# Norms taken into the products of attention, tables moved to GpSimd, and a reordered opening

**Profiler page.** How to read it: one execution, slowest core, us unless ns; L and a number is a source line. 1 busy time by engine, 2 the same in 40 slices (tenths; PEclk the granted TensorE clock), 3 DMA queues, 4 the chain that set the end, 5 groups by cost and what they waited for, 6 DMA issues and landing times. The chain is left out here.

```text
span 2929.1 us, 37611 instructions
## 1 busy us (share of the span) xinstructions
PE 2601.7 (89%) x13581; PEld 2117.6 (72%) x13582; DVE 1915.5 (65%) x2368; ACT 1515.6 (52%) x1875; POOL 90.4 (3%) x115
## 2 busy tenths in 40 slices
PE   6889887997869698998978879998998999999998
PEld 5678765776765486887757657777887777777777
DVE  4555545796668544555455459885454889888888
ACT  3544335443221343444444347774443777777776
POOL 0000011000143000000100000000000000000000
PEclk9999988998887898999989879999998999999999
DMA  8346512455200541464414239995554899999996
GB/s 276 133 153 191 164 58 94 144 179 164 68 2 1 201 158 58 159 198 147 144 40 147 72 115 365 327 361 188 183 182 152 313 319 348 330 357 330 358 328 225
DMA packets 333583, 566.24 MB, mean 193 GB/s; under 512 B 21929, under 2 KB 126712, under 8 KB 333080
## 3 DMA queue, kind: packets, MB, share of 16 engines
q1 hardware_dynamic: 333464, 564.59, 56.9%
HBM read 561.19 MB, written 6.50 MB: 194 GB/s over the span
## 5 line engine op out<-in xcount | busy, mean ns | idle before, releaser
L1240 DVE TENSOR_TENSOR weights_split<-ring,weights_split 128x1024 fp32r<-128x1024 f32 x676 | 819.3, 1224 | 266.5 <-ACT weights_split L1235 229.2
L1315 PE MATMUL ps<-weights_split,expert_split 128*128 128x512 f32 x3864 | 914.6, 394 | 25.9 <-DVE expert_split L1411 17.7
L1235 ACT ACTIVATE weights_split<-ring 128x1024 fp32r<-128x1024 f32 x676 | 715.3, 1061 | 353.1 <-PE ps L1315 341.8
L1315 PEld LDWEIGHTS ps<-weights_split,expert_split 128*128 128x128 f32 x3864 | 722.3, 189 | 193.2 <-DVE weights_split L1240 38.2
L289 DVE TENSOR_TENSOR weights_split<-ring,weights_split 128x2048 fp32r<-128x2048 f32 x182 | 413.4, 2272 | 418.0 <-ACT weights_split L280 417.4
L280 ACT ACTIVATE weights_split<-ring 128x2048 fp32r<-128x2048 f32 x182 | 345.0, 1896 | 436.4 <-PE ps L460 259.0
L459 PE MATMUL ps<-normed_split,weights_split 128*128 128x512 f32 x1248 | 446.4, 400 | 25.5 <-PEq L342 25.1
L460 PE MATMUL ps<-normed_split,weights_split 128*128 128x256 f32 x1248 | 353.7, 283 | 0.0
L459 PEld LDWEIGHTS ps<-normed_split,weights_split 128*128 128x128 f32 x1248 | 239.6, 192 | 82.1 <-issue 27.5
L365 PE MATMUL ps<-weights_split,hidden_split 128*128 128x512 f32 x1032 | 244.4, 393 | 17.4 <-DVE weights_split L289 9.3
L460 PEld LDWEIGHTS ps<-normed_split,weights_split 128*128 128x128 f32 x1248 | 239.9, 192 | 1.4
(11 more groups left out here) (393 smaller groups left out, 2339.0 us busy)
## 6 DMA issues: line engine op xcount, KB each, us to landing
ring<-moe_w_gate SPq DMA_DIRECT2D x112, 1024.0 KB, 5.2
ring<-moe_w_up SPq DMA_DIRECT2D x112, 1024.0 KB, 5.3
ring<-moe_w_down SPq DMA_DIRECT2D x112, 1024.0 KB, 5.2
ring<-mlp_w_up SPq DMA_DIRECT2D x32, 1024.0 KB, 5.5
ring<-mlp_w_down SPq DMA_DIRECT2D x32, 1024.0 KB, 5.0
ring<-xa_w_kv SPq DMA_DIRECT2D x16, 1024.0 KB, 5.2
ring<-moba_w_qkv SPq DMA_DIRECT2D x12, 1024.0 KB, 12.2
ring<-da_w_qkv SPq DMA_DIRECT2D x12, 1024.0 KB, 5.2
```

The costliest lines, as they stand in the source:

```text
L1235: nc.scalar.activation(split_piece(p, 0), ring_piece(p), ACT.Copy).then_inc(high.sem, 1)
L1240: nc.vector.tensor_tensor(split_piece(p, 1), ring_piece(p), split_piece(p, 0).bitcast(F32), ALU.subtract)\
L1315: last = nc.tensor.matmul(ps[:, banks[half][tt], :], stationary(s, k, tt), split_piece(p, i)[:, kk * NW:(kk + 1) * NW], start=(opens and n ...
```

**Starting point.**

| what | value |
|---|---|
| median of three runs | 2938.03 us |
| profiled execution, its own time | 2930.94 us |
| its span in the profile | 2929.1 us |
| TensorE (PE) matmul busy | 2601.7 us (89%) |
| VectorE (DVE) busy | 1915.5 us (65%) |
| ScalarE (ACT) busy | 1515.6 us (52%) |
| GpSimd (POOL) busy | 90.4 us (3%) |
| mean granted clock of TensorE | 0.937 |
| one chunk of the second MLP, late, without tables (683.16 to 694.16) | 11.0 us |

**Computes.**

```python
def rms_norm_2(x, gain):
    xf = x.astype(F32)
    y = xf * lax.rsqrt(jnp.mean(xf * xf, axis=-1, keepdims=True) + NORM_EPS)
    return (y * gain.astype(F32)).astype(x.dtype)

def memory_cross_attention(h, mem_n, w_q, w_kv, q_gain, k_gain, w_o):
    b, t, _ = h.shape
    m = mem_n.shape[1]
    q = rms_norm_2((h @ w_q).reshape(b, t, MEM_HEADS, MEM_HEAD_DIM), q_gain).astype(F32)
    k, v = jnp.split(mem_n @ w_kv, 2, axis=-1)
    k = rms_norm_2(k.reshape(b, m, MEM_HEADS, MEM_HEAD_DIM), k_gain).astype(F32)
    v = v.reshape(b, m, MEM_HEADS, MEM_HEAD_DIM).astype(F32)
    p = jax.nn.softmax(jnp.einsum('bthd,bmhd->bhtm', q, k) * MEM_HEAD_DIM ** -0.5, axis=-1)
    o = jnp.einsum('bhtm,bmhd->bthd', p, v).reshape(b, t, D_MODEL)
    return o.astype(h.dtype) @ w_o
...
    q = rms_norm_2(q.reshape(b, t, DIFF_HEADS, 2, DIFF_HEAD_DIM), q_gain).astype(F32)
    k = rms_norm_2(k.reshape(b, t, DIFF_HEADS, 2, DIFF_HEAD_DIM), k_gain).astype(F32)
```

**Patch.** The cross-attentions and the differential attention call a new function, which runs the twelve tiles of q, k and v and takes into the same stage the norm of the memory and the norms over heads, with the sums of a unit one unit behind its products. The norm stages turn x by pairs of feature tiles instead of by halves of the tokens. In the opening the first gain row is loaded ahead of the weights and the other rows later; the first weight tile alone is split ahead of the first norm. GpSimd makes the S5 tables. Ahead of the sparse attention two weight tiles are split earlier. The diff, cut to its core:

```diff
-        stage(core, pe=pe, act=act, dve=dve, uses=len(order))
+        stage(core, pe=pe, act=act, dve=dve, pool=beside.tables_pool if beside else None, uses=len(order))
         if ahead:
-            core.hi(e, core.taken + WS_BUFS)
+            core.hi(e, core.taken + (1 if opening else WS_BUFS))
             last.then_inc(*freed.up())
+        if opening:
+            core.hi(e, core.taken + WS_BUFS)
...
-        for tt in range(TT):
-            e.wait_ge(*scaled.at(tt + 1))
-            for k in range(KD):
-                last = nc.tensor.transpose(core.ps[:, k // 2, k % 2 * T + tt * P:k % 2 * T + (tt + 1) * P],
-                                           xs[:, tt, k * P:(k + 1) * P], core.c("ident"))
-                if tt == TT - 1 and k % 2 == 1:
-                    last.then_inc(*turned.up())
+        for b in range(4):
+            for tt in range(TT):
+                if b == 0:
+                    e.wait_ge(*scaled.at(tt + 1))
+                for k in (2 * b, 2 * b + 1):
+                    last = nc.tensor.transpose(core.ps[:, b, k % 2 * T + tt * P:k % 2 * T + (tt + 1) * P],
+                                               xs[:, tt, k * P:(k + 1) * P], core.c("ident"))
+            last.then_inc(*turned.up())
...
-    def sp(e):
-        e.wait_ge(*mem_landed.at(0))
-    stage(core, sp=sp)
...
-        norm_stage(core, mem, MS, at_col("norm_mem_2", 8 * layer), 0)
-        qkv_products(core, core.XS, MS, qk, vN, None)
...
-    gpe, gact, gdve = grouped_norm(core, qk, 16, MD, "norm_xattn", gain, SCR)
-    stage(core, pe=gpe, act=gact, dve=gdve)
...
+    with core.scoped("memory_split", [P, 2, KD, T], F32R) as MS:
+        qkv_normed(core, 1, gain, qk, vN, (mem, MS, mem_gain, mem_landed))
...
+def qkv_normed(core, per_unit, gain, qk, vN, memory=None, lead=None, pool=None):
...
+    one = per_unit == 1
+    size = 256 if one else 64
+    R = 32 if one else 64
...
+    SUMS, SPREAD = 6, (7, 7, 7, 2, 7, 2, 3, 6)
...
+    def pe(e):
+        def pick(u):
...
+            if one:
+                e.wait_ge(*halves_added.at(u + 1))
+                first = u % 4 + 1
+                last = nc.tensor.matmul(ps[0:R, SUMS, cols], c("pick_all")[:, PICK - first:PICK - first + R],
+                                        both[:, u % 2, :], start=(u % 4 == 0), stop=(u % 4 == 3))
+            else:
+                e.wait_ge(*squares.at(u + 1))
+                first = 2 * (u % 4)
+                for t in range(2):
+                    last = nc.tensor.matmul(ps[32 * t:32 * t + 32, SUMS, cols],
+                                            c("pick")[:, PICK - first:PICK - first + 32],
+                                            sq[:, u % 2, t * T:(t + 1) * T], start=(u % 4 == 0), stop=(u % 4 == 3))
+            last.then_inc(*sums.up())
+        def spread_unit(j):
+            if j == 0:
+                e.wait_ge(*spreader_made.at(1))
+            if j % 4 == 0:
+                e.wait_ge(*inverse_.at(j // 4 + 1))
+            if j in (1, 2):
+                e.wait_ge(*normed.at(j))
+            if j == 3:
+                e.wait_ge(*freed.at(8))
+            if j == 4:
+                e.wait_ge(*normed.at(4))
+            if j == 7:
+                e.wait_ge(*roots.at(2))
+            for t in range(2):
+                m = j % 4 if one else 2 * (j % 4) + t
+                last = nc.tensor.matmul(ps[:, SPREAD[j], t * T:(t + 1) * T], spreader[0:2 * R, m * P:(m + 1) * P],
+                                        split[0:2 * R, :], start=True, stop=True)
+            last.then_inc(*spread.up())
+        for u in range(8):
+            w = core.weights(e, t0 + u)
+            xs = core.XS if u < 4 else MS
+            if u >= 2:
+                e.wait_ge(*freed.at(u - 1))
+            if u == 4 and memory:
+                e.wait_ge(*mem_split.at(4))
+            for t in range(2):
+                for k in range(KD):
+                    last = wide_product(core, ps[:, 2 * (u % 2) + t, :], w, (ALL, k, slice(t * P, (t + 1) * P)),
+                                        xs, k, k == 0, k == KD - 1)
+            core.fill(last, bank=True, tile=True)
+            if u == 0 and memory:
+                for tt in range(TT):
+                    e.wait_ge(*mem_scaled.at(tt + 1))
+                    for k in range(KD):
+                        last = nc.tensor.transpose(ps[:, 4 + k // 2, k % 2 * T + tt * P:k % 2 * T + (tt + 1) * P],
+                                                   mem[:, tt, k * P:(k + 1) * P], c("ident"))
+                        if tt == TT - 1 and k % 2 == 1:
+                            last.then_inc(*mem_turned.up())
+            if u == 2 and memory:
+                pick(0)
+            if u >= (2 if memory else 1):
+                pick(u - 1)
+            if u >= 6:
+                spread_unit(u - 6)
+        for i in range(4):
+            half, j = i // 2, i % 2
+            if i == 2:
+                e.wait_ge(*freed.at(8))
+            w = core.weights(e, t0 + 8 + i)
+            for tt in range(TT):
+                for k in range(4):
+                    last = product(core, ps[:, v_bank(half, tt), :], w, (ALL, k, ALL), halves(MS),
+                                   (ALL, 4 * j + k, slice(tt * P, (tt + 1) * P)), j + k == 0, 4 * j + k == 7, tokens=True)
+                if j == 1 or tt == TT - 1:
+                    core.fill(last, bank=(j == 1), tile=(tt == TT - 1))
+            if i == 0:
+                pick(7)
+                spread_unit(2)
+                spread_unit(3)
+            if i == 2:
+                for j in (4, 5, 6, 7):
+                    spread_unit(j)
...
+            e.wait_ge(*mem_landed.at(0))
+            nc.scalar.activation(core.a(4096, D), mem[:, 0, :], ACT.Square, accum_out=st[:, 0:1]).then_inc(*mem_sums.up())
+            for tt in range(TT):
+                e.wait_ge(*(mem_sums, mem_sums_dve)[tt].at(1))
...
+        core.hi(e, t0 + WS_BUFS)
+        for i in range(12):
+            if i < 8:
+                core.wait_bank(e, i)
+                if i >= 2:
+                    e.wait_ge(*freed.at(i - 1))
+                nc.scalar.activation(two(low[:, i % 2, :]), ps[:, 2 * (i % 2):2 * (i % 2) + 2, T:2 * T], ACT.Copy)\
+                    .then_inc(*low_kept.up())
+            if i == 4:
+                e.wait_ge(*sums.at(4))
+                nc.scalar.activation(root, ps[0:R, SUMS, 0:T], ACT.Sqrt, bias=eps(E_EPS256 if one else E_EPS64, R))\
+                    .then_inc(*roots.up())
+            if i == 8:
+                e.wait_ge(*sums.at(8))
+                nc.scalar.activation(root, ps[0:R, SUMS, T:2 * T], ACT.Sqrt, scale=1.0 / size, bias=eps(E_EPS, R))\
+                    .then_inc(*roots.up())
+            core.hi(e, min(t0 + i + 1 + WS_BUFS, t0 + 13))
+            if i < 8:
+                e.wait_ge(*freed.at(i + 1))
+                if i >= 2:
+                    e.wait_ge(*(halves_added if one else sums).at(i - 1))
+                nc.scalar.activation(sq[:, i % 2, :], flat(qk[:, 2 * i:2 * i + 2, :]), ACT.Square).then_inc(*squares.up())
+            if i == 0 and memory:
+                for b in range(4):
+                    e.wait_ge(*mem_turned.at(b + 1))
+                    for j in range(2):
+                        k = 2 * b + j
+                        last = nc.scalar.activation(MS[:, 0, k, :], ps[:, 4 + b, j * T:(j + 1) * T], ACT.Identity,
+                                                    scale=mem_gain(k))
+                    last.then_inc(*mem_high.up())
...
+    def dve(e):
+        def invert(phase):
+            e.wait_ge(*roots.at(phase + 1))
+            core.link(e, "dve", V.reciprocal(inv, root))
+            if phase:
+                e.wait_ge(*spread.at(4))
+            core.link(e, "dve", V.tensor_copy(split[0:R, :], inv))
+            V.tensor_tensor(split[R:2 * R, :], inv, split[0:R, :].bitcast(F32), ALU.subtract)\
+                .then_inc(*inverse_.up())
+        def apply(j):
+            e.wait_ge(*spread.at(j + 1))
+            if one:
+                for t in range(2):
+                    last = V.scalar_tensor_tensor(qk[:, 2 * j + t, :], qk[:, 2 * j + t, :], gain(2 * j + t),
+                                                  ps[:, SPREAD[j], t * T:(t + 1) * T], ALU.mult, ALU.mult)
+            else:
+                last = V.scalar_tensor_tensor(flat(qk[:, 2 * j:2 * j + 2, :]), flat(qk[:, 2 * j:2 * j + 2, :]),
+                                              gain(2 * j), ps[:, SPREAD[j], :], ALU.mult, ALU.mult)
+            last.then_inc(*normed.up())
...
+        core.lo(e, t0 + WS_BUFS)
+        for i in range(12):
+            if i < 8:
+                e.wait_ge(*low_kept.at(i + 1))
+                V.tensor_tensor(qk[:, 2 * i:2 * i + 2, :], ps[:, 2 * (i % 2):2 * (i % 2) + 2, 0:T], two(low[:, i % 2, :]),
+                                ALU.add).then_inc(*freed.up())
+            if i == 10:
+                for j in (4, 5, 6, 7):
+                    apply(j)
```

(190 more changed lines are left out.)

40 lines of the change are left out of this document (16 added, 24 removed).

**Effect.** New time over old: 0.9676, so faster.

The kernel takes 2841.68 us in the median (2837.52 to 2843.40, four runs) against 2938.26 us before (2933.53 to 2943.28, four runs): a ratio of 0.9676, 95% interval 0.9651 to 0.9702. The two profiled executions are 87.5 us apart, the medians 96.6; the profiled execution of before, at 2930.94 us, was quicker than its four runs.

What follows compares the result with a forecast made beforehand. Where the change acts, every engine was taken to wait for chains of norms between products. Savings 38 + 13 + 7 + 10 + 3 = 71 us, some 4 more for TensorE pausing less: 2938 - 75 = 2863 us, range 2838 to 2886.

Steps and rivals of the forecast that it cites:

- 4 for the clock: Whole kernel: some 4 us more saved because TensorE pauses less, added to the 71 us of the other terms.
- Cross-attention: Two cross-attentions: norms moved into the products save 9.5 + 21.5 - 3.7 - 8.5, about 19 us each, 38 us for both.
- the memory's transposes: Each cross-attention: turning the memory on TensorE still has to be paid among the products, 3.68 us.
- sums and spreading: Each cross-attention: eight sums and sixteen spreading products move into the products, at 0.23 us each about 5.5 us.
- bubbles: Each cross-attention: 3 us added for idle gaps around the square roots, as weight-tile splits wait behind one more copy.
- the 9.5 and 21.5 forecast: Each cross-attention: first product about 9.5 us earlier; of 23 us between last V copy and attention, about 1.5 must stay.
- Differential attention: Differential attention: loses a stage of the same kind, without a memory and with twice the sums, saving about 13 us.
- Opening: Kernel start: first products wait for rows landing at 19.17 us though only one is needed; saves about 7 us.
- then the first tile's split bounds it: Opening: once only one row is awaited, the split of the first weight tile sets when products start; about 7 us saved.
- Tables: Nine chunks at 11.0 us would take 99 us instead of 111.2; of 12 us, 10 counted; GpSimd needs about 76 us.
- the threefold that the forecast feared: Tables: GpSimd taking three times the estimate and slowing VectorE adds about 115 us, total about 2990 us; slower 0.03.
- Sparse attention: Ahead of the sparse attention's projection: the earlier split of weights saves 3 us.

**Why the time fell, and why the prediction's sum was too small.**

The main cause is the norms over heads and of the memory taken into the products of q, k and v. With that part alone in the kernel before, the time was 2859.47 us against 2937.14 (ratio 0.9738, 0.9701 to 0.9775), and the three stretches that hold it were 72.5 us shorter, the same as in the whole change (72.2 of the 87.5 us between the two traces). The prediction was 2863 us with a range of 2838 to 2886; the measured 2841.68 us is near its fast end, and the sum of its terms, 71 us plus 4 for the clock, was 21.6 us short of the medians' difference. Terms missed on both sides. Between the two traces, 87.5 us apart, the sum is 12.5 us short: the three attention stretches gave 21.2 us more than forecast and the sparse attention 3.5 more, the opening and the tables together 7.5 less, the other stretches lost 0.7, and the 4 us for the clock lie inside the attention stretches. So it is in part by misses that cancel that the time came out inside the range.

- **Cross-attention: 19 us each were forecast, 27.7 and 24.6 came.** The step that failed is what the moved work costs among the products. Forecast were 3.7 us for the memory's transposes, 5.5 for sums and spreading and 3 for bubbles, 12.2 in all. In the second cross-attention the products with all of this took 78.8 us up to the last V copy, and without it 69.0 before: 9.8 us. There are no bubbles: sums, spreading and the products between them have no idle time before them. The transposes took 1.9 us, 0.12 apiece, where they took 0.23 apiece before, in a stretch (1541.80 to 1560.90 us) whose granted clock was 0.73 on average. The sums and the spreading went the other way: priced at 0.23 us apiece, 5.5 us, they kept TensorE busy for 4.8 and 2.9 us, which hides part of the two other misses. The work outside shrank by 9.8 us ahead of the first product and 22.8 us ahead of attention, close to the 9.5 and 21.5 forecast. The attention and projection behind took 1.8 us less as well. In the first cross-attention the products grew by the same 9.8 us and the work ahead of them shrank by the same 9.8 us, but its norm over heads had stood 25.9 us between the last V copy and attention, not 23.1; the forecast read the second one for both. The spreading makes the difference, in the kernel before, first and second cross-attention:

```profile
L781 PE MATMUL ps<-arena 8*128 8x256 f32 x32 | 14.0, 633 | 2.5 <-DVE arena L789 2.5
L781 PE MATMUL ps<-arena 8*128 8x256 f32 x32 | 11.2, 527 | 2.5 <-DVE arena L789 2.5
```

- **What hides the chain is the one unit between products and sums.** With the sums moved directly behind their own unit the kernel took 2981.01 us, worse than before the change, and the three stretches 140.8 us more. TensorE idled 97.6 us for the squares, and it was busy 41.8 us longer with the same number of instructions: products behind a wait took 0.63 us instead of 0.39. The granted clock of the stretch 1599 to 1683 us there was 0.74, a mix of the two levels 2.4 and 1.2 GHz, and in the same phase of after it was 1.00. So an exposed chain costs its waits and then slow products behind them. The Trainium skill, "TensorE: Matmul & The Clock Gate", section "HAM oscillation — how this bites in real kernels", describes waits for data that leave TensorE cold for the work behind them; the 0.63 us products behind 5.15 us waits agree.
- **Clock: 4 us forecast for the whole kernel, right in size where it can be read.** The attention and projection behind the old norms of the two cross-attentions took 2.0 and 1.8 us longer than now. In the first 7 us of that attention the granted clock was 0.66 and 0.70 before the change, and 1.00 in both behind it. What the clock gave inside the norms is part of the terms above.
- **Part of the gain is a cheaper form, which the prediction didn't separate.** With the inverse norms spread by plain float32 products, in the same place, the stretches were 5.3, 6.0 and 6.8 us longer. Split into float32r halves these products take 3 us in the second cross-attention and as plain float32 in the same place 8; in a stage of their own, as plain float32, they took 11.2.
- **Memory's norm: right in size.** Put back as its own stage, with the short stage that waits for the memory, it cost 8.0 and 6.4 us; the forecast's terms, 9.5 less 3.7, make 5.8.
- **Differential attention: 13 us forecast, 19.9 came.** The term was sized by analogy, a stage of the same kind with twice the sums, and not read from rows of its own. Before, 26.9 us lay between the last V copy and attention, now 0.35; the products with the sums and the spreading took 77.1 us instead of 69.2, and again no bubbles came (the sums, L1100, were busy 5.0 us). The attention and projection behind took 1.1 us less.
- **Opening: 7 us forecast, 2.6 came.** The step "then the first tile's split bounds it" is wrong. VectorE was done at 21.3 us, but the stage ended when the queue had taken the later weight tiles, at 24.05 us, and the first product came at 24.57 instead of 29.29. Of these 4.7 us the products gave back 1.0 (70.4 us instead of 69.5, with a granted clock of 0.75 between 20 and 40 us where it was 1.00 before) and the attention behind them the rest. In the other traces with the reordered opening unchanged the stretch ends between 151.75 and 154.51 us, so 2 to 5 us of gain. With those loads asked for after the opening the first product came at 21.75 us and attention no earlier: ScalarE waited 14.5 us for tiles, TensorE 3.1 us for one of their splits, and the products took 3.5 us more.
- **Tables: 10 us forecast, 6.9 came.** The step that failed took GpSimd and VectorE to be nearly independent: 10 of the 12 us that it read for the tables were counted as gain. With the doubling left out the second MLP took 192.6 us, with it on GpSimd 198.5, with it on VectorE 205.3: of 12.7 us that the tables cost on VectorE, GpSimd gives back 6.9. GpSimd was busy 117 us with them where the forecast had 76; that is half as much again, not the threefold that the forecast feared. Two timelines of after over the same microseconds, GpSimd first, then VectorE, show the two taking turns:

```profile
635.58 1.29 POOL L2541 TENSOR_TENSOR toep<-arena 128x512 f32<-128x512 f32 x1
636.95 2.97 POOL L2541 TENSOR_TENSOR arena<-toep,arena 128x512 f32<-128x512 f32 x1
```

```profile
631.37 0.68 DVE L544 TENSOR_TENSOR arena<-ps,arena 128x512 f32<-128x512 f32 x1
632.09 1.07 DVE L552 SCALAR_TENSOR_TENSOR arena<-arena 128x512 f32<-128x512 f32 x1
633.85 0.75 DVE L555 TENSOR_TENSOR hidden_split<-arena,hidden_split 128x512 fp32r<-128x512 f32 x1 [0.70 <-ACT hidden_split L525]
635.66 3.35 DVE L287 TENSOR_TENSOR weights_split<-ring,weights_split 128x2048 fp32r<-128x2048 f32 x1 [1.07 <-ACT weights_split L278]
```

  The split of 2.29 us takes 3.35: GpSimd's operation began 0.08 us ahead of it. GpSimd's next, 1.04 us where nothing is in its way, takes 2.97, and ends 0.91 us after the split does. The addition that reads PSUM (L544) keeps its 0.68 us. The Trainium skill, "SBUF — State Buffer", section "SBUF: two separate sides", says that VectorE with two SBUF inputs and a reading GpSimd exclude each other for a whole instruction; these rows agree. The stage had room: GpSimd was done at 667.8 us of 686.8, so the tables didn't outlast the stage.
- **Sparse attention: 3 us forecast, 6.5 in this trace.** In the traces with this part of the change the stretch takes 140.8 to 144.4 us against 147.3 without it, so 3 to 6.5 us. Transposes by pairs of tiles: nothing was forecast, and no run isolates them; the first MLP with its norm took 193.51 us before and 193.48 after.

What stays open: no run removes a stage's end alone, so the share of the meeting of all engines in the 23 to 27 us ahead of attention isn't told apart from the norm's chain. And of the 96.6 us between the medians the traces hold 87.5. The executions of before range over 2922 to 2943 us in this study, and nothing here tells apart what sets one.

**What to carry to other kernels.**

A norm between two rows of products costs its whole chain, and the slow products behind the wait; if its sums run one unit behind, inside the products, it costs only its own work on TensorE. In the second cross-attention the two norms cost 9.8 us there in place of 32.6 us around the products. Before work is moved to an engine that idles, look at whether its operations and those of the engine it relieves slow each other: here 5.8 of 12.7 us stayed. And where a stage ends with all engines meeting, the queue that issues loads is one of them.

**What was not expected of the hardware.**

- TensorE's granted clock took a good part of the cost of waits: with the sums directly behind their products an exposed wait of 5.15 us per unit made the unit 13.7 us long instead of 6.4, so about 2 us of it are slower products.
- GpSimd needed 1.04 us for 128x512 products alone and up to 3.22 beside VectorE; VectorE's 2.29 us split took up to 3.38. VectorE's addition that reads PSUM kept its 0.68 us.
- The queue of loads held the opening's end by 2.8 us (21.27 to 24.05) with nothing left for any engine to compute.
